# Attention's filler groups and query halves in another order around and inside the loop

**Trace summary.** One profiled execution on the slowest core, in us unless ns is written; L12 is line 12 of the kernel. 1 busy time (PEld: TensorE's weight loads), 2 busy tenths in 40 slices (PEclk: granted clock), 3 DMA queues, 4 the chain that ended last, 5 costly groups with the idle time before them and its releaser, 6 DMA issues.

```text
span 1282.6 us, 22420 instructions; the slowest of 8 cores (1277.1 to 1282.6 us)
## 1 busy us (share of the span) xinstructions
PE 1168.0 (91%) x7072; PEld 592.1 (46%) x7196; DVE 724.2 (56%) x1512; ACT 608.2 (47%) x932; POOL 301.6 (24%) x331
## 2 busy tenths in 40 slices
PE   1999999999999989988889899987889899989998
PEld 0554444444444444446555544433434444444443
DVE  4455555555555756656746634544566575566333
ACT  4754444444444257645555554434654555555200
POOL 3211111111100013221313214222235344243110
PEclk9999999999999989999999999998999999999999
DMA  9996776677775118214000096400120000003167
GB/s 162 144 155 94 105 115 99 100 107 105 110 115 100 49 51 164 66 23 61 2 1 1 3 140 101 66 1 1 24 43 2 1 2 1 1 1 67 66 207 252
DMA packets 83650, 93.37 MB, mean 73 GB/s; under 512 B 49872, under 2 KB 53200, under 8 KB 83536
## 3 DMA queue, kind: packets, MB, share of 16 engines
q0 software_dynamic: 29008, 52.50, 27.5%
q1 hardware_dynamic: 54528, 39.43, 12.5%
HBM read 124.48 MB, written 8.39 MB: 104 GB/s over the span
## 4 chain that ended last, share of the span: by engine, by line
PE 79%; issue 6%; ACT 6%; DVE 5%; POOL 2%; DMA 2%; DVEq 0%; ACTq 0%; POOLq 0%
PE ps_all L447 15%; PE ps_all L430 14%; PE ps_all L623 5%; PE ps_all L1213 4%; PE ps_all L1694 4%; PE ps_all L1404 4%; PE ps_all L1430 4%; PE ps_all L1439 4%; PE ps_all L875 4%; PE ps_all L861 3%; PE ps_all L1421 3%; PE ps_all L419 2%; PE ps_all L1249 2%; PE ps_all L853 2%; ACT arena L920 2%
## 5 line engine op out<-in xcount | busy, mean ns | idle before, releaser
L447 PE MATMUL ps_all<-arena 128*128 128x512 bf16 x872 | 211.2, 381 | 7.6 <-ACT arena L306 6.4
L430 PE MATMUL ps_all<-arena 128*128 128x512 bf16 x873 | 208.2, 379 | 1.2
L372 DVE TENSOR_TENSOR arena<-ps_all,arena 128x512 bf16<-128x512 f32 x112 | 77.5, 692 | 171.3 <-PE ps_all L447 169.5
L306 ACT ACTIVATE arena<-ps_all 128x1024 bf16<-128x1024 bf16 x68 | 69.6, 1024 | 199.7 <-PE ps_all L419 198.9
L447 PEld LDWEIGHTS ps_all<-arena 128*128 128x128 bf16 x896 | 87.6, 98 | 111.2 <-issue 8.3
L267 POOL DMA_DIRECT2D arena<-x x112 | 59.8, 536 | 315.5 <-PE ps_all L430 230.8
L430 PEld LDWEIGHTS ps_all<-arena 128*128 128x128 bf16 x896 | 85.1, 98 | 91.3 <-issue 0.3
L285 ACT ACTIVATE arena<-arena 128x1024 bf16<-128x1024 bf16 x112 | 117.9, 1053 | 9.6 <-DMA arena<-x 5.7
L1462 ACT ACTIVATE arena<-ps_all 128x1024 bf16<-128x1024 f32 x96 | 97.7, 1022 | 28.4 <-PE ps_all L1375 28.3
L623 PE MATMUL ps_all<-arena 128*128 128x512 bf16 x374 | 89.3, 388 | 3.6 <-ACT arena L479 3.1
L384 DVE SCALAR_TENSOR_TENSOR arena<-ps_all,arena 128x512 f32<-128x512 f32 x112 | 83.4, 745 | 0.0
(11 more groups left out here) (166 smaller groups left out, 1793.6 us busy)
## 6 DMA issues: line engine op xcount, KB each, us to landing
arena<-x POOLq DMA_DIRECT2D x112, 256.0 KB, 10.0
arena<-x SPq DMA_DIRECT2D x34, 512.0 KB, 5.5
arena<-w_in POOLq DMA_DIRECT2D x4, 2048.0 KB, 16.7
out<-arena SPq DMA_DIRECT2D x16, 512.0 KB, 3.8
arena<-w_in POOLq DMA_DIRECT2D x3, 1024.0 KB, 14.6
arena<-w_in POOLq DMA_DIRECT2D x1, 3072.0 KB, 26.0
arena<-w_in POOLq DMA_DIRECT2D x8, 256.0 KB, 11.4
arena<-w_ret_o POOLq DMA_DIRECT2D x1, 2048.0 KB, 19.7
```

The lines of the kernel that those rows point to most:

```text
L430: o = e.matmul(banks[PS_J[u % 3]], lhsT=xr[s % RX][:, 128 * b:128 * (b + 1)], rhs=kp[s % RK], start=(j == 0), stop=(j == 7))
L447: o = e.matmul(banks[PS_K[s % 2]], lhsT=xTs[:, k, :], rhs=w_kg[:, k, :], start=(k == 0), stop=(k == 7))
```

**Timings so far.**

- time, median of 3 (lowest, highest): 1284.66 us (1283.43, 1284.76)
- profiled execution: 1284.16 us, span of its slowest core 1282.6 us
- spans of the 8 cores: 1277.1 to 1282.6 us
- busy share PE, DVE, ACT, POOL: 91%, 56%, 47%, 24%
- mean granted TensorE clock, slowest core: 0.985
- PE in the chain that ended last: 79%

**Reference program.**

```python
h = _rmsnorm(x, norm_g)
proj = jnp.einsum('bsd,de->bse', h, w_in)
rq, rk, rv, rg, aq, ak, av, ag, mr, ma = _split_columns(proj)
...
y_r = jnp.einsum('bse,ed->bsd', jax.nn.silu(rg) * ret, w_ret_o)
aq = _rmsnorm(aq.reshape(B, S, ATT_Q_HEADS, ATT_HEAD_DIM), q_norm_g)     # 16 heads of 64
ak = _rmsnorm(ak.reshape(B, S, ATT_KV_HEADS, ATT_HEAD_DIM), k_norm_g)    # 4 heads of 64
...
# per block of 128 queries, keys of the blocks before, at and after it
s = jnp.einsum('bqhgd,bkhd->bhgqk', qi, ki).astype(f32) * scale + alibi[None]
s = jnp.where(valid[None, None, None], s, -jnp.inf)
m = jnp.maximum(jnp.max(s, axis=-1, keepdims=True), sink_b)
p = jnp.exp(s - m)
denom = jnp.sum(p, axis=-1, keepdims=True) + jnp.exp(sink_b - m)
o = jnp.einsum('bhgqk,bkhd->bqhgd', (p / denom).astype(v.dtype), vi)
...
y_a = jnp.einsum('bse,ed->bsd', jax.nn.silu(ag) * att, w_attn_o)
merged = jax.nn.sigmoid(mr) * y_r + jax.nn.sigmoid(ma) * y_a
return x + jnp.einsum('bsd,de->bse', merged, w_out)
```

**Modification.** The first query half goes into step 18 of the key stage (with the square of half 0 kept in `att`, as `qn` is in use there until the last key transposes). `PRO` holds three gate groups and then one more, halves 1 and 2 and one `tq`; half 3 and the second `tq` go into the loop. In each tile the odd half of the next tile's queries comes first, `tq` stands at the fourth step, the even half of the tile after it at the end of that step; the gate groups are spread one to a step, with one behind `ta`; the first four tiles get four groups each instead of 6, 6, 2 and 2. VectorE's and GpSimd's order of mean, power and norm follows. No work is added or removed.

```diff
--- before.py
+++ after.py
@@ -1121,6 +1121,11 @@
     tmp = [A(191, 1024, BF16), A(206, 1024, BF16)]
     ssa, msa, rsa = A(46.75, 64, F32), A(46.8125, 64, F32), A(46.875, 64, F32)
     rec = A(46.9375, 32, F32, "p (r g) -> p r g", r=2)
+
+    def squares_of(i):
+
+        return att[:, 0:512] if i == 0 else qn[:, 512 * (i % 2):512 * (i % 2 + 1)]
+
     PS_S, PS_PV, PS_G = [[0, 1], [2, 3]], [4, 5], [6, 7]
     t_s, a_s, v_p, t_pv, v_rec, v_att = (sem("t_s"), sem("a_s"), sem("v_p"), sem("t_pv"), sem("v_rec"),
                                          sem("v_att"))
@@ -1142,21 +1147,22 @@
         for n in range(NOWN):
             b, t = n // 4, n % 4
             s = 6 * n
-            if n:
-                F[s + 1].append(("ta", n - 1))
-                if n + 1 < NOWN:
-                    F[s + 1].append(("tq", n + 1))
-            if n + 2 < NOWN:
-                F[s + 1].append(("q", 2 * (n + 2)))
-                F[s + 4].append(("q", 2 * (n + 2) + 1))
             if b:
                 groups = branch_order(b - 1) + [("ag", 8 * b + j) for j in range(8)]
                 mine = groups[6 * t:6 * (t + 1)]
+                places = [0, 1, 3, 4, 4, 5] if t == 0 else [0, 1, 2, 3, 4, 5]
             else:
-                mine = [("mr", 20 + 6 * t + j) for j in range(6)] if t < 2 else [("ag", 2 * t + j) for j in range(2)]
-            places = [0, 0, 3, 3, 4, 5] if t == 0 else [0, 3] if b == 0 and t >= 2 else [0, 0, 2, 3, 3, 5]
+                mine = ([("mr", 20 + j) for j in range(12)] + [("ag", 4 + j) for j in range(4)])[4 * t:4 * (t + 1)]
+                places = [0, 2, 4, 5]
+            if n + 1 < NOWN:
+                F[s].append(("q", 2 * n + 3))
+                F[s + 3].append(("tq", n + 1))
+            if n:
+                F[s + 1].append(("ta", n - 1))
             for g, k in zip(mine, places):
                 F[s + k].append(g)
+            if n + 2 < NOWN:
+                F[s + 3].append(("q", 2 * n + 4))
         return F
 
     KSTEPS = 18 + KLAG
@@ -1168,11 +1174,12 @@
         seq = [("mr", 0), ("mr", 1)] + [("ro", 24 + j) for j in range(8)] + [("mr", j) for j in range(2, 20)]
         for j, g in enumerate(seq):
             F[3 + j * (KSTEPS - 3) // len(seq)].append(g)
+        F[18].append(("q", 0))
         return F
 
     KFILL = kv_fillers()
     FILL = fillers()
-    PRO = [("q", 0), ("ag", 0), ("q", 1), ("ag", 1), ("q", 2), ("tq", 0), ("ag", 2), ("q", 3), ("ag", 3), ("tq", 1)]
+    PRO = [("ag", 0), ("q", 1), ("ag", 1), ("ag", 2), ("q", 2), ("tq", 0), ("ag", 3)]
     EPI = [("ta", NOWN - 1)] + branch_order(3)
     order = [g for s in range(KSTEPS) for g in KFILL[s]] + PRO + [g for s in range(NS) for g in FILL[s]] + EPI
     place = {g: u for u, g in enumerate(order)}
@@ -1227,6 +1234,22 @@
         e.wait_ge(a_mr, i + 1)
         e.wait_ge(a_ro, i + 1)
         e.scalar_tensor_tensor(out=y, in0=tmA[i % 2], scalar=1.0, in1=y, op0=ALU.add, op1=ALU.mult).then_inc(v_mr, 1)
+
+    def pe_query(e, i, bank):
+        if i == 0:
+            e.wait_ge(d_waq, 16)
+        for k in range(8):
+            o = e.matmul(bank, lhsT=hT_tile(i // 2)[:, k, :], rhs=w_aq[:, k, 512 * (i % 2):512 * (i % 2 + 1)],
+                         start=(k == 0), stop=(k == 7))
+        o.then_inc(t_qp, 1)
+
+    def act_query(e, i, bank):
+        e.wait_ge(t_qp, i + 1)
+        if i == 0:
+            e.wait_ge(v_ssk, 18)
+        else:
+            e.wait_ge(v_qn, i)
+        e.activation(out=qraw, in_=bank, func=AF.Copy).then_inc(a_qr, 1)
 
     def pe_attkv(e):
         e.wait_ge(d_wakv, 16)
@@ -1263,6 +1286,8 @@
                 filler_free(e, g)
                 if g[0] == "ro":
                     pe_ret_out(e, g[1], banks[g_bank(g)])
+                elif g[0] == "q":
+                    pe_query(e, g[1], banks[g_bank(g)])
                 else:
                     pe_merge_gate(e, g[1], banks[g_bank(g)])
 
@@ -1284,6 +1309,8 @@
             for g in KFILL[s]:
                 if g[0] == "ro":
                     act_ret_out(e, g[1], banks[g_bank(g)])
+                elif g[0] == "q":
+                    act_query(e, g[1], banks[g_bank(g)])
                 else:
                     act_merge_gate(e, g[1], banks[g_bank(g)])
             hq = s - 4
@@ -1397,13 +1424,7 @@
             filler_free(e, g)
             bank = banks[g_bank(g)]
             if kind == "q":
-                n, half = i // 2, i % 2
-                if i == 0:
-                    e.wait_ge(d_waq, 16)
-                for k in range(8):
-                    o = e.matmul(bank, lhsT=hT_tile(n)[:, k, :], rhs=w_aq[:, k, 512 * half:512 * (half + 1)],
-                                 start=(k == 0), stop=(k == 7))
-                o.then_inc(t_qp, 1)
+                pe_query(e, i, bank)
             elif kind == "tq":
                 e.wait_ge(v_qn, 2 * i + 2)
                 for k in range(8):
@@ -1466,12 +1487,7 @@
             kind, i = g
             bank = banks[g_bank(g)]
             if kind == "q":
-                e.wait_ge(t_qp, i + 1)
-                if i == 0:
-                    e.wait_ge(v_ssk, 18)
-                else:
-                    e.wait_ge(v_qn, i)
-                e.activation(out=qraw, in_=bank, func=AF.Copy).then_inc(a_qr, 1)
+                act_query(e, i, bank)
             elif kind == "tq":
                 e.wait_ge(t_qt, i + 1)
                 if i >= 2:
@@ -1540,8 +1556,7 @@
         def mean_square(i):
 
             e.wait_ge(p_sq, i + 1)
-            e.tensor_reduce(out=ssa[:, 0:8], in_=qn[:, 512 * (i % 2):512 * (i % 2 + 1)].rearrange(
-                "p (h d) -> p h d", h=8), op=ALU.add, axis=AX.X).then_inc(v_ssa, 1)
+            e.tensor_reduce(out=ssa[:, 0:8], in_=squares_of(i).rearrange("p (h d) -> p h d", h=8), op=ALU.add, axis=AX.X).then_inc(v_ssa, 1)
             e.wait_ge(v_ssa, i + 1)
             if i:
                 e.wait_ge(p_rsa, i)
@@ -1551,6 +1566,8 @@
         def norm_queries(i):
             c = i % 2
             e.wait_ge(p_rsa, i + 1)
+            if i == 0:
+                e.wait_ge(t_kt, 18)
             e.tensor_tensor(out=qn[:, 512 * c:512 * (c + 1)].rearrange("p (g r d) -> p r g d", g=4, r=2),
                             in0=qraw.rearrange("p (r g d) -> p r g d", r=2, g=4),
                             in1=rsa[:, 0:8].rearrange("p (r g) -> p r g", r=2).unsqueeze(3)
@@ -1559,10 +1576,7 @@
         def filler(g):
             kind, i = g
             bank = banks[g_bank(g)]
-            if kind == "q" and i < 4:
-                mean_square(i)
-                norm_queries(i)
-            elif kind == "ta" and i % 4 == 3:
+            if kind == "ta" and i % 4 == 3:
                 b = i // 4
                 e.wait_ge(a_ta, i + 1)
                 e.wait_ge(v_ag, 8 * b + 8)
@@ -1587,37 +1601,42 @@
                 e.scalar_tensor_tensor(out=tmp[i % 2], in0=tmA[i % 2], scalar=1.0, in1=bank, op0=ALU.add,
                                        op1=ALU.mult).then_inc(v_ao, 1)
 
-        for g in PRO:
-            filler(g)
+        mean_square(0)
+        filler(("ag", 0))
+        norm_queries(0)
+        mean_square(1)
+        filler(("ag", 1))
+        norm_queries(1)
+        filler(("ag", 2))
+        mean_square(2)
+        filler(("ag", 3))
         table(0)
+        norm_queries(2)
         for s in range(NS):
+            k, i = s % 6, 2 * (s // 6) + 3
             if s + 1 < NS:
                 table(s + 1)
+            if k == 1 and i < 2 * NOWN:
+                mean_square(i)
+            elif k == 2 and i < 2 * NOWN:
+                norm_queries(i)
             for g in FILL[s]:
                 filler(g)
-            k, i = s % 6, 2 * (s // 6 + 2)
-            if k == 2 and i < 2 * NOWN:
-                mean_square(i)
-            elif k == 5 and i < 2 * NOWN:
+            if k == 4 and i + 1 < 2 * NOWN:
                 mean_square(i + 1)
+            elif k == 5 and i + 1 < 2 * NOWN:
+                norm_queries(i + 1)
             if s % 3 == 2:
                 normalise(s // 3)
-            if k == 3 and i < 2 * NOWN:
-                norm_queries(i)
-            elif k == 0 and 0 < s and i - 2 < 2 * NOWN:
-                norm_queries(i - 1)
         for g in EPI:
             filler(g)
 
     def pool_att(e):
         def square(i):
-            c = i % 2
             e.wait_ge(a_qr, i + 1)
             if i >= 2:
                 e.wait_ge(t_qt, i // 2)
-            elif i == 0:
-                e.wait_ge(t_kt, 18)
-            e.tensor_tensor(out=qn[:, 512 * c:512 * (c + 1)], in0=qraw, in1=qraw, op=ALU.mult).then_inc(p_sq, 1)
+            e.tensor_tensor(out=squares_of(i), in0=qraw, in1=qraw, op=ALU.mult).then_inc(p_sq, 1)
 
         def power(i):
             e.wait_ge(v_msa, i + 1)
@@ -1632,10 +1651,13 @@
             e.tensor_tensor(out=mrg_blk[b][:, j, :], in0=mrg_blk[b][:, j, :], in1=tmp[i % 2],
                             op=ALU.add).then_inc(p_mg, 1)
 
-        for i in range(4):
+        for i in range(3):
```

(12 more changed lines are left out.)

**Predicted.** The prediction took TensorE to set the pace in attention, with its idle time and lower-clock time to win: 7 + 2 + 4 + 6 = 19 us off 1284.7, so 1266 us, range 1256 to 1277.

**Outcome.** Faster: a run takes 0.65% less time than it did.

The change took 1275.84 us (median of 4, 1275.12 to 1276.69), the kernel before 1284.41 (median of 4). The ratio is 0.9935, 95% interval 0.9918 to 0.9952: faster by 8.6 us, where 18.7 were forecast: inside the range by 1.2 us, with less than half of the forecast gain. The profile is that of core 4 (span 1274.0 us, clock 0.985, as before). In some executions of these kernels the cores of one die ran longer at a lower granted clock: the ratios leave those out, and the medians of the experiments include them, which moves none by more than 0.7 us.

The account below looks back on a forecast made before the run.

Parts of the forecast that it names:

- That share of the loop: Attention's loop: 4 us gained in the first four tiles and 6 us in the later ones, held with the smallest certainty.
- Of 8.8 us of waits ahead of the loop 2 stay: Ahead of attention's loop: TensorE's waits for normed queries and gate products shrink from 8.8 to 2 us, 7 us gone.
- 2 us of lower clock behind the last wait come back: Behind the last wait ahead of the loop: 15 matmuls lost some 2.4 us to the clock; 2 us counted back.
- Four groups in each of the first four tiles give 4 us: Loop's first four tiles: four gate groups each even out TensorE's idle time and low clock in tiles three and four, 4 us.
- In the later tiles the 9.1 us for the bank of the output's transposes go: Later tiles: a group now stands between, ending eight query-half waits of 9.1 us; some return as other waits, 6 us gained.
- The way to the other side: Loop: transposes three steps after their odd half lose 3 us in each of 15 tiles, about 1310 us; slower given 0.06.

**Why the prediction was wrong: the sum right ahead of the loop, wrong inside it.**

The forecast was 19 us off (1266 us), as 7 us of waits ahead of the loop, 2 us of lower clock behind them, 4 us in the first four tiles and 6 us in the later ones. Measured were 8.6 us (1275.84 us, ratio 0.9935, 0.9918 to 0.9952): 9.1 us ahead of the loop, where 9 were forecast, and 0.5 us lost from the first scores to the output projection, where a gain of 10 was forecast. That share of the loop is the step that failed.

**The main cause of the measured gain** is the earlier start of attention's loop: the first scores run at 863.4 us instead of 874.9, 11.4 us sooner, and 2.3 us of work (one query half, one set of transposes) is owed to the loop. That leaves 9.1 us; the last groups and all 16 tiles together give back 0.5. With the part ahead of the loop undone and the new deal kept, the kernel took 1284.34 us, the old time (ratio 0.9994, 0.9982 to 1.0005). The converse does not hold either: with that part alone and the old deal of the groups it took 1283.59 us (0.9988, 0.9977 to 0.9999). The first scores then ran as early as in the change, but from there to the end the cores took 415.0 us instead of 410.6, with 7.8 us of waits for VectorE in the first two tiles instead of 4.7. So neither half of the change gains by itself. The early start is where the time comes from, and it needs first tiles that can follow it; how much of the loss with the old deal belongs to the way in which that run joined the two halves in tile 0 is not shown.

**The main cause of the missing gain** is that the query transposes in the fourth step stood too early: in seven of 15 tiles they waited 1.6 to 2.9 us for the norm of a half that had been multiplied three steps before, 16.9 us in all, and PE ran at the lower clock behind five of these waits. In the kernel before, the loop's query transposes waited for norms too, but 6.6 us in five times: these waits grew by 10.3 us, about what the forecast missed. With transposes that wait for no norm the kernel took 1255.72 us, 20.1 us less. That run says what all the waits for a norm cost; the kernel before without its own was not run.

Step by step:

- *Of 8.8 us of waits ahead of the loop 2 stay, and the first half costs little in the key stage.* Nearly right. 2.8 us stayed, so 6.1 went instead of 7. The half in the key stage cost 0.5 us instead of 1.7, as it filled a wait of 1.2 us for a norm of keys (in the kernel with that part undone the 1.2 us are back). The forecast had no term for this.
- *2 us of lower clock behind the last wait come back.* Missed. The slow groups among those waits (8 matmuls in 2.33 and 8 in 3.18 us, where 1.89 is full clock) did go: 1.7 us that the forecast did not count. So the 9.1 us ahead of the loop are 6.1 of waits, 1.2 in the key stage and 1.7 of clock, and that they match the forecast 9 is in part luck. The loss behind the start of the loop only moved: in place of 15 matmuls in 5.93 us, eight took 2.92 us behind the first wait in tile 0, and seven 2.94 us in tile 1. The clock from 860 to 900 us rose just from 0.89 to 0.91.
- *Four groups in each of the first four tiles give 4 us.* They gave 2.2. The forecast read the stretch from 900 to 940 us as the third and fourth tile; it holds most of the second, the third and 4.5 us of the fourth. The evening out was right, and the waits at the products with the values (1.4 and 1.6 us) went. What was left out: in the tiles with four groups only two of them stand between the odd half and its transposes, so the norm came 2.35, 2.30, 2.31 and 1.55 us late, 8.5 us in four tiles. With a group put ahead of the transposes in these four tiles alone the kernel took 1270.16 us, 5.7 us less than the change.
- *In the later tiles the 9.1 us for the bank of the output's transposes go, a third comes back: 6 us.* They went, and tiles 4 to 11 gained 0.3. The term failed in what comes back: gate groups, mostly the one put behind the output's transposes, wait 8.5 us for banks that VectorE has to read first, and tiles 4, 8 and 12 wait 2.6 to 2.9 us each for a norm. For tiles 4 to 11 the timelines' waits of PE add up to 12.9 us before and 11.1 after, and matmul groups at the lower clock lose 1.6 before and 3.7 after: 14.5 against 14.8.
- *The way to the other side, that the transposes come too early: the norm takes 11 us against 8 us of PE work, 3 us in each of 15 tiles, 1310 us.* The mechanism was the right one, the size was not: it came in seven tiles, with 2.4 us on average. It came where only two gate groups stand between the half and the transposes: in tiles 0 to 3, and in tiles 4, 8 and 12, where VectorE also does eight products for 2.8 us ahead of the norm. In the other eight tiles three groups stand there, and the same chain was hidden. I had priced it as all tiles or none, and given it a small chance; by tiles it belonged into the sum.
- *The end.* Not in the forecast: behind the last products with the values PE waits 2.25 us for VectorE (before 1.65), and the first 15 matmuls then take 5.03 us instead of 3.40. The wait is 0.6 us of the 1.4 that tiles 12 to 15 lost, and the slow matmuls are the 1.7 us lost behind them. No run isolates it.

Nor was it enough to move the transposes: one group later in every tile, the wait for the norm fell to 4.3 us, but 11.5 us of waits for a bank came, and the kernel took 1276.87 us. Two banks in turn tie each group to the one two places ahead. Whoever puts a short piece (0.6 us of transposes) between two long ones leaves VectorE 0.6 us to free the bank; before, it had a group's 1.7 us. In tiles 0 to 3 ScalarE frees the bank of most groups, and the move paid.

The Trainium skill, "TensorE: Matmul & The Clock Gate" (What's actually happening), says that the clock is gated by how busy the engine has been of late, and is at half rate unless activity lifts it. This case agrees: the lower level shows right behind waits, as in tile 4, where seven matmuls took 3.06 us behind a wait of 2.6 us (1.67 us at full clock), though not behind every wait of that size.

What stays open: how the last 7 us of the 20.1 split into clock and small gaps (they are the difference of total and waits; the mean granted clocks of the two kernels give an estimate of 6.6 us for the clock), and what the part ahead of the loop would give with the old deal and a better joint in tile 0.

**What to carry to other kernels.**

When work is dealt anew between engines, follow one item's whole chain (here copy, square, mean, power, norm, 8.0 us from copy to norm in tile 4) for each kind of tile and compare it with the work that PE has left in just that tile: tiles with fewer groups, or with an extra task of the in-order engine, are the ones that wait. And check each new neighbour in a rotation of two buffers: what stands one place ahead is the time that the reader of the other buffer gets. A lead won ahead of a loop is kept only if the first iterations can follow it.

**What the runs showed of the hardware that was not expected.**

- Waits of nearly the same length did and did not cost clock. Waits of 2.3 to 2.9 us were followed by matmuls at the lower of the two clock levels (1.2 GHz) in tiles 0, 1, 4, 8 and 12, and by none in tile 2 (2.31 us) and tile 3 (1.55 us). Each such fall cost 1.0 to 2.4 us of matmul time on top of the wait. Without the waits for a norm the clock was 1.00 from 860 to 1140 us. Tiles 1 and 2 of the change, the query transposes and the half behind them:

```profile
894.50 0.61 PE L1431 MATMUL ps_all<-arena 128*128 128x128 bf16 x8 [2.30 <-DVE arena L1571]
895.16 2.94 PE L1242 MATMUL ps_all<-arena 128*128 128x512 bf16 x7
...
913.74 0.61 PE L1431 MATMUL ps_all<-arena 128*128 128x128 bf16 x8 [2.31 <-DVE arena L1571]
914.40 1.67 PE L1242 MATMUL ps_all<-arena 128*128 128x512 bf16 x7
```

- GpSimd's power over 128x8 elements took 1.64 us in six of its 32 instances in this trace, 1.72 and 1.81 us in two, and 1.89 to 1.93 us in 24. In all of the 24 VectorE was in a table product (two inputs from SBUF, 0.69 us) during the power's first 0.4 us. In four of the six at 1.64 us no such instruction of VectorE ran beside it. But one power of 1.64 us had a table product that began 1 us after it, and the three beside the eight products of 128x512 elements (also two inputs from SBUF) took 1.81, 1.72 and 1.64 us. The Trainium skill, "GPSIMD Engine Reference" (Specifications), says that GpSimd shares its SBUF interfaces with VectorE and contends with VectorE instructions that have two inputs from SBUF or run in a 2-port mode. The 24 agree with that, the last four show that it is not the whole account, and no run separates it.
